# The 32 rest rows of a mixture-of-experts down product: float32 from the raw weights, in four column tiles

## The chip, the cores and the metric

One core of one Trainium2 chip runs the whole program in one launch. The metric is the device time of one execution in microseconds (us); lower is better.

## The reference, cut to what matters

The reference is one inference step of a two-layer decoder in float32 over 520 tokens (512 of a prompt, 8 samples): a token mixer, then a channel mixer. The channel mixer of layer 0 is a dense SwiGLU; that of layer 1 sends each token to the best two of eight experts and adds their outputs by weight:

```python
def swiglu(h, wg, wu, wd):
    return (jax.nn.silu(h @ wg) * (h @ wu)) @ wd

def moe_swiglu(h, router_w, wg, wu, wd):
    ...
    for e in range(N_EXPERTS):
        out = out + comb[..., e:e + 1] * swiglu(h, wg[e], wu[e], wd[e]).astype(jnp.float32)
```

An expert has wg and wu of 1024 x 1408 and wd of 1408 x 1024. The change is in the product with wd, the down product.

## The kernel before, in words

**Work and tiles.** Weights come from HBM in slabs of 128 x 1024 float32 (512 KB). The experts are done in passes: a pass takes up to CAP = 160 tokens of one expert, and this input needs 8 passes, run in a hardware loop (`expert_pass`, in the code of each engine). The 1408 hidden features of an expert are FE_TILES = 11 tiles of 128. A tile f needs a gate slab, an up slab and a down slab, 33 slabs a pass (S_JOB). The order is written by hand: gate(f), up(f), down(f - 1), and `down_slab(f)` says which slab of the pass is the down slab of tile f.

**The split.** Products are kept near float32 accuracy by splitting each operand into a high and a low part in the format float32r: ACT writes w_hi from the raw slab (`split_hi`, L859), DVE writes w_lo = raw - w_hi (`split_lo`, L1247), and PE multiplies high by high, high by low and low by high. w_hi and w_lo have SPL = 3 places each, so the split of slab n waits until PE has done slab n - 3 (semaphore slab_done). Raw slabs have RAW_ALL = 11 places in a ring (`raw_slab`, `place`). SP asks for the next slab of a place when the slab before it in that place has been split: `split_whole(slab_before(n), j)` waits for DVE's lo_ready (L624). SP's loads go out strictly in order.

**A tile on each engine.** PE does the gate and up products (L2339, 320 columns: high and low part of the inputs; L2341, 160 columns). DVE sums the two halves of the gate product (gsum, L1884), ACT applies the sigmoid (msig, L1175), DVE multiplies (ma, L1888), sums the up product (usum, L1894) and multiplies again (L1896): ma is the activation, 128 features x 160 tokens. ACT rounds it to the high part (L1181, L1159), and DVE subtracts to get the low part, in two pieces (`lo_of_act`, L1924). Between these steps ACT and DVE do the three splits of the tile, in an order written by hand.

**The down product** (`down`, L2345) has the tokens as its stationary side: the 128 main tokens in six matmuls of 512 columns (L2353) into banks 4 and 5 of PSUM, and the REST = 32 remaining tokens in four matmuls of 512 columns (L2359) into banks 6 and 7. For these the stationary side has 64 columns, 32 low and 32 high parts beside each other, so that the output has 64 rows, of which rows 0 to 31 and 32 to 63 have yet to be added. Sums run over all 11 tiles in PSUM.

**The end of a pass.** DVE copies the main rows out (L1912), ACT the 64 rest rows (L1189), both into yt; POOL stores yt to the table token_slots in HBM (`store_y`): the main rows, then 32 rest rows, and after these have landed the other 32 with an adding DMA. A small POOL instruction (L817) between them makes the order sure. After the last pass DVE adds the two parts instead (`add_rest`, L1919), POOL stores them, and five gathers by token (`rows_back`, L827) bring the outputs back for the last norm. POOL also loads the tokens of the next pass (`load_rows`: the main rows and four pieces of the rest rows, L788).

**Float32 without a split.** The helper `exact` (L1995) multiplies plain float32 operands; its matmuls have line 1997.

Of the kernel before, what the change touches and what calls it, by code (L numbers as in the profile page):

```python
# [21 lines left out]
P = 128  # L22
# [134 lines left out]
def decoder(nc, slabs, x_in, vectors, if_bias, gate_w, pool_w, consts, ml_m0, ml_n0, ml_C0,  # L157
# [193 lines left out]
    usum = sb("usum", [P, CAP], where=moe)  # L351
    msig = sb("msig", [P, CAP], where=moe)
    ma = sb("ma", [P, 2, CAP], where=moe)
    ma_parts = sb("ma_parts", [P, 2, 2 * CAP], F32R, where=moe)
    moe.close()

    loaded = sem("loaded")
# [83 lines left out]

    rst_cleared = sem("rst_cleared")
    y_main, tail_table = sem("y_main"), sem("tail_table")
    rest_stored = sem("rest_stored")
    y_copied, y_added, y_stored, all_stored = (sem(n) for n in ("y_copied", "y_added", "y_stored", "all_stored"))
    first_in = [sem(f"first_in{i}") for i in range(5)]
    second_in = [sem(f"second_in{i}") for i in range(5)]
    last_stored = sem("last_stored")
# [54 lines left out]
    def split_whole(n, j=0):  # L503

        return lo_ready, rests(n, j)

    def out_ps(o):
        return ps[:, 2 * (o % 2):2 * (o % 2) + 2, 0:HALF]
# [75 lines left out]
    @block.sync  # L584
    def _(sp):
        sp.dma_start(vec[:], vectors).then_inc(vectors_in, 16)
        def load(n):
            if n >= MOE0 + RAW:
                sp.wait_ge(slab_done, ROUTER + 1)
            elif n >= RAW:  # L590
                sp.wait_ge(*split_whole(slab_before(n)))
            sp.dma_start(raw_slab(n), slab_source(n)).then_inc(arrived[place(n)], 16)

            l, i = divmod(n - 6 - Z_MO, LAYER1)
            if 0 <= i < N_GATES:
                sp.wait_ge(*evac(l * O_LAYER1 + Z_MO + i))
                sp.dma_start(gates_kept[l, i], sq[:, i % 2]).then_inc(gate_stored[i % 2], 16)


        turns_from = S_MIX + 2 * FF_REST  # L600
        for i in range(2):
            half = slice(i * KT // 2, (i + 1) * KT // 2)
            sp.dma_start(x[:, half], x_in[:, half]).then_inc(x_in_half[i], 16)
            load(i)
        sp.dma_start(con[:], consts).then_inc(loaded, 16)
        sp.dma_start(ifb[:], if_bias).then_inc(loaded, 16)
        for n in range(2, turns_from):
            load(n)
        with sp.Fori(0, FF_TURNS) as j:
            for n in range(turns_from, turns_from + FF_TURN):  # L610
                sp.wait_ge(*split_whole(slab_before(n), j))
                sp.dma_start(raw_slab(n), slabs[bass.ds(j * FF_TURN + n, 1)].rearrange(
                    "o p k c -> p (o k) c")).then_inc(arrived[place(n)], 16)
        for n in range(turns_from + FF_TURNS * FF_TURN, MOE0 + RAW_ALL):
            load(n)
        sp.wait_ge(rt.sem, rt.after("tables"))
        passes_sp = sp.value_load(jt[:, NJ:NJ + 1], min_val=E, max_val=PASSES)
        with sp.Fori(0, passes_sp) as j:
            own = sp.value_load(jt[:, bass.ds(j, 1)], min_val=0, max_val=(E - 1) * S_JOB)
            after = sp.value_load(jt[:, bass.ds(j + 1, 1)], min_val=0, max_val=(E - 1) * S_JOB)  # L620
            for i in range(RAW_ALL, S_JOB + RAW_ALL):
                n = MOE0 + i
                first = own + n if i < S_JOB else after + (n - S_JOB)
                sp.wait_ge(*split_whole(slab_before(n), j))  # L624
                sp.dma_start(raw_slab(n),
                             slabs[bass.ds(first, 1)].rearrange("o p k c -> p (o k) c")).then_inc(
                                 arrived[place(n)], 16)
        for i in range(5):
            sp.wait_ge(fin_out, i + 1)
            cols = slice(P * i, P * i + tile_rows(i))  # L630
            sp.dma_start(y_out[:, :, cols], x[:, :, cols]).then_inc(st_y, 16)
        sp.wait_ge(st_y, 80)
        sp.wait_ge(st_keep, 16)
# [3 lines left out]
    def _(pool):  # L637
# [169 lines left out]
        def store_y(j, landed):  # L807

            pool.wait_ge(y_main, j + 2)
            pool.wait_ge(rst_cleared, j + 1)  # L810
            pool.dma_start(slots[bass.ds(j * CAP, P)], yt[:, 0]).then_inc(landed, 16)
            rest = slots[bass.ds(j * CAP + P, REST)]
            if landed is y_stored:
                pool.wait_ge(y_copied, j + 2)
                pool.dma_start(rest, yt[0:REST, 1]).then_inc(rest_stored, 16)
                pool.wait_ge(rest_stored, j * 16 + 16)
                nc.gpsimd.tensor_tensor(rst[0:1, 1:2], rst[0:1, 0:1], rst[0:1, 0:1],  # L817
                                        ALU.add).then_inc(rst_cleared, 1)
                pool.dma_start(rest, yt[REST:2 * REST, 1], accum_op=ALU.add).then_inc(landed, 16)
            else:  # L820
                pool.wait_ge(y_added, 1)
                pool.dma_start(rest, yt[0:REST, 1]).then_inc(landed, 16)

        def rows_back(to, k, i, landed):

# [8 lines left out]
            store_y(j, y_stored)  # L834
        pool.wait_ge(gathered, last * 2 + 2)
        load_rows(last * CAP + CAP)
        def stored(value, n):

            pool.wait_ge(y_stored, value)
            pool.wait_ge(rst_cleared, last + 1)  # L840
            nc.gpsimd.tensor_tensor(rst[0:1, 0:1], rst[0:1, 0:1], rst[0:1, 0:1], ALU.add).then_inc(all_stored, 1)
            pool.wait_ge(all_stored, n)

        stored(last * 32 + 16, 1)
        for i in range(5):
            rows_back(first, 0, i, first_in)
        store_y(last, last_stored)
        pool.wait_ge(last_stored, 32)
        for i in range(5):
            rows_back(second, 1, i, second_in)  # L850

# [1 line left out]
    def _(act):  # L853
# [297 lines left out]
        def first_tile(j):  # L1151

            s0, f0 = MOE0, j * FE_TILES
            split_hi(s0 + 3, j)
            act.wait_ge(m_sum, f0 + 1)
            nc.scalar.activation(msig[:], gsum[:], ACT.Sigmoid).then_inc(m_sig, 1)
            split_hi(s0 + down_slab(0), j)
            act.wait_ge(m_act, f0 + 1)
            nc.scalar.activation(ma_parts[:, 0, 0:CAP], ma[:, 0], ACT.Copy).then_inc(m_hi, 1)  # L1159
            split_hi(s0 + down_slab(0) + 1, j)  # L1160

        def other_tiles(j):
# [6 lines left out]
            for f in range(1, FE_TILES):  # L1169
# [8 lines left out]
                if f < last:  # L1178
                    split_hi(s0 + down_slab(f - 1) + 2, j)
                act.wait_ge(m_act, f0 + (f + 1))  # L1180
                nc.scalar.activation(ma_parts[:, f % 2, 0:CAP], ma[:, f % 2], ACT.Copy).then_inc(m_hi, 1)  # L1181
            split_hi(s0 + down_slab(last - 1) + 2, j)
            gathered_hi(j + 1, 1)
            gathered_hi(j + 1, 0)
            split_hi(s0 + down_slab(last) + 2, j)
            split_hi(s0 + 2, j + 1)
            act.wait_ge(slab_done, j * S_JOB + (s0 + S_JOB))
            act.wait_ge(y_stored, j * 32 + 16)
            nc.scalar.activation(yt[0:2 * REST, 1].rearrange("p (a d) -> p a d", a=2), ps[0:2 * REST, 6:8],  # L1189
                                 ACT.Copy).then_inc(y_copied, 1)  # L1190

        def last_norm():

# [45 lines left out]
    def _(dve):  # L1239
# [636 lines left out]
        def expert_pass(j):  # L1876
# [31 lines left out]
            gathered_lo(j + 1, 0)  # L1908
            split_lo(s0 + down_slab(last) + 2, j)
            dve.wait_ge(slab_done, j * S_JOB + (s0 + S_JOB))  # L1910
            dve.wait_ge(y_stored, j * 32 + 16)
            nc.vector.tensor_copy(yt[:, 0].rearrange("p (a d) -> p a d", a=2), ps[:, 4:6]).then_inc(y_main, 1)  # L1912
            split_lo(s0 + 2, j + 1)

        def add_rest(n):

            dve.wait_ge(y_copied, n)
            rest_rows = yt[0:REST, 1].rearrange("p (a d) -> p a d", a=2)
            tt_op(rest_rows, rest_rows, ps[REST:2 * REST, 6:8], ALU.add).then_inc(y_added, 1)  # L1919

        def lo_of_act(f, f0):
            dve.wait_ge(m_hi, f0 + (f + 1))
            for cols, lo_at in ((slice(0, P), CAP + REST), (slice(P, CAP), CAP)):
                tt_op(ma_parts[:, f % 2, lo_at:lo_at + cols.stop - cols.start], ma[:, f % 2, cols],  # L1924
                      ma_parts[:, f % 2, cols].bitcast(F32), ALU.subtract).then_inc(m_lo, 1)

        def last_norm():

# [39 lines left out]
        for l in range(DEPTH):  # L1968
# [13 lines left out]
            else:  # L1982
# [2 lines left out]
                shares_end()  # L1985
                with dve.Fori(0, passes_dve) as j:
                    expert_pass(j)
                add_rest(passes_dve + 1)
        last_norm()

    @block.tensor
    def _(pe):
# [335 lines left out]
        def expert_pass(j):  # L2328
# [16 lines left out]
            def down(f):  # L2345

                s = down_slab(f)
                slab_ready_of(j, s)
                pe.wait_ge(m_lo, 2 * (f0 + (f + 1)))
                parts, slot_n = ma_parts[:, f % 2], (s0 + s) % SPL  # L2350
                for a, (at, w) in enumerate(((0, w_hi), (0, w_lo), (CAP + REST, w_hi))):
                    for hf_ in range(2):
                        mm(ps[:, 4 + hf_], parts[:, at:at + P], w[:, slot_n, 4 * hf_:4 * hf_ + 4],  # L2353
                           start=f == 0 and a == 0, stop=f == FE_TILES - 1 and a == 2)
                if f == 0:
                    pe.wait_ge(y_copied, j + 1)
                for a, w in enumerate((w_hi, w_lo)):
                    for hf_ in range(2):
                        ins = mm(ps[0:2 * REST, 6 + hf_], parts[:, P:CAP + REST],  # L2359
                                 w[:, slot_n, 4 * hf_:4 * hf_ + 4],  # L2360
                                 start=f == 0 and a == 0, stop=f == FE_TILES - 1 and a == 1)
                ins.then_inc(slab_done, 1)

            for f in range(FE_TILES):
# [187 lines left out]
```

## Time and profile before

| | |
|---|---|
| median of 3 runs | 2068.82 us (2068.78 to 2068.99) |
| span of the profiled execution | 2067.5 us |
| the profiled execution's own time, taken as the median | 2068.8 us, so 1.3 us around the span |
| PE busy | 2023.6 us, 98% of the span, 15539 matmuls |
| PE weight loads busy | 1940.5 us, 94% |
| DVE, ACT, POOL busy | 63%, 41%, 11% |
| expert passes | 8 of 73.3 us, from about 1450 to 2035 us |

A group of instructions in the profile has the line, engine, operation, tiles written and read, and count, then its busy time and the mean of one. Matmuls are pipelined, so the mean of one is longer than the distance between two; distances are read from starts in the timeline. PEld is the weight load of a matmul.

### The profile page before, as it was taken

The page shows a single profiled execution, that of the slowest core. Times are in us where ns is not written, and L with a number is a line of the kernel's source. Part 1 is how long each engine was busy: PE and PEld are TensorE (multiplying, and loading weights), DVE is VectorE, ACT ScalarE, POOL GpSimd, SP SyncE. Part 2 cuts the span into 40 slices and gives each one's busy share as a digit, 9 for nine tenths or more (in the row PEclk, how much of TensorE's full clock was granted, in tenths as well). Part 3 has the DMA queues.
Part 4 walks back from the last instruction along what each step waited for, and adds up shares of the span by engine and source line. Part 5 has one row for each costly group of instructions (what it writes and reads, how often), then busy time and mean ns, then how long its engine had stood idle before and what let it go on. Part 6 is the DMA issues. An engine that isn't in the chain of part 4 may idle for free.

```text
span 2067.5 us, 38778 instructions
## 1 busy us (share of the span) xinstructions
PE 2023.6 (98%) x15539; PEld 1940.5 (94%) x15539; DVE 1302.8 (63%) x1978; ACT 844.1 (41%) x1211; POOL 225.3 (11%) x364
## 2 busy tenths in 40 slices
PE   7999999999999999999999999999999999999995
PEld 7999999999999999999999999999889888888885
DVE  5564556675555553344655476667888888888887
ACT  4412323443433222233223225434555555555554
POOL 0002431010000000000014311101100000000021
PEclk9999999999999999999999999999999999999997
DMA  5233347567222323222253385634887888788785
GB/s 187 82 107 116 109 175 268 165 187 285 93 92 83 98 91 97 92 87 88 62 165 108 98 301 187 182 108 149 294 259 253 254 261 262 246 259 260 244 304 174
DMA packets 110417, 358.45 MB, mean 173 GB/s; under 512 B 14488, under 2 KB 18656, under 8 KB 110024
## 3 DMA queue, kind: packets, MB, share of 16 engines
q1 hardware_dynamic: 88472, 282.13, 42.2%
q0 software_dynamic: 21824, 74.58, 11.1%
q8 instruction: 92, 1.51, 0.3%
q14 instruction: 29, 0.24, 0.0%
HBM read 309.91 MB, written 47.20 MB: 173 GB/s over the span
## 4 chain that ended last, share of the span: by engine, by line
PE 93%; DVE 3%; ACT 2%; issue 1%; DMA 1%; POOL 0%; ACTq 0%; SPq 0%; DVEq 0%; POOLq 0%
PE ps L2003 60%; PE ps L2339 11%; PE ps L1997 7%; PE ps L2353 5%; PE ps L2341 5%; PE ps L2359 3%; ACT w_hi L859 2%; DVE w_lo L1247 1%; DMA raw<-slabs 0%; PE ps L2262 0%; DVE gsum L1884 0%; DMA second<-token_slots,order 0%; DVE h_lo L1256 0%; PE ps L2270 0%; DVE rs L1266 0%
## 5 line engine op out<-in xcount | busy, mean ns | idle before, releaser
L1247 DVE TENSOR_TENSOR w_lo<-raw,w_hi 128x1024 fp32r<-128x1024 f32 x320 | 395.9, 1237 | 265.3 <-ACT w_hi L859 262.5
L2003 PE MATMUL ps<-h_hi,w_hi 128*128 128x260 f32 x2544 | 524.5, 287 | 14.9 <-DVE h_lo L1256 13.7
L2003 PE MATMUL ps<-h_hi,w_lo 128*128 128x260 f32 x2544 | 513.0, 283 | 0.0
L2003 PE MATMUL ps<-h_lo,w_hi 128*128 128x260 f32 x2544 | 512.1, 283 | 0.0
L859 ACT ACTIVATE w_hi<-raw 128x1024 fp32r<-128x1024 f32 x320 | 335.5, 1053 | 382.7 <-PE ps L2003 374.9
L2003 PEld LDWEIGHTS ps<-h_hi,w_hi 128*128 128x128 f32 x2544 | 395.1, 189 | 20.1 <-DVE w_lo L1247 13.7
L2003 PEld LDWEIGHTS ps<-h_hi,w_lo 128*128 128x128 f32 x2544 | 392.6, 189 | 0.0
L2003 PEld LDWEIGHTS ps<-h_lo,w_hi 128*128 128x128 f32 x2544 | 392.3, 189 | 0.0
L2339 PE MATMUL ps<-hg,w_hi 128*128 128x320 f32 x1408 | 368.8, 345 | 3.5 <-DVE w_lo L1247 2.6
L2341 PE MATMUL ps<-hg,w_lo 128*128 128x160 f32 x1408 | 333.6, 237 | 0.0
L2339 PEld LDWEIGHTS ps<-hg,w_hi 128*128 128x128 f32 x1408 | 264.3, 188 | 14.5 <-DVE w_lo L1247 6.5
L2341 PEld LDWEIGHTS ps<-hg,w_lo 128*128 128x128 f32 x1408 | 268.7, 191 | 3.3
L1247 DVE TENSOR_TENSOR w_lo<-raw_more,w_hi 128x1024 fp32r<-128x1024 f32 x168 | 205.4, 1223 | 39.0 <-ACT w_hi L859 38.3
L859 ACT ACTIVATE w_hi<-raw_more 128x1024 fp32r<-128x1024 f32 x168 | 174.0, 1049 | 9.5 <-PE ps L2341 8.3
L2353 PE MATMUL ps<-w_hi,ma_parts 128*128 128x512 f32 x352 | 114.9, 408 | 3.0 <-DVE w_lo L1247 3.0
L1175 ACT ACTIVATE msig<-gsum 128x160 f32<-128x160 f32 x80 | 27.0, 338 | 135.3 <-DVE gsum L1884 135.3
L2003 PE MATMUL ps<-br_lo,w_hi 128*128 128x260 f32 x384 | 77.3, 283 | 0.0
L2003 PE MATMUL ps<-br_hi,w_hi 128*128 128x260 f32 x384 | 77.1, 282 | 0.0
L2003 PE MATMUL ps<-br_hi,w_lo 128*128 128x260 f32 x384 | 77.0, 282 | 0.0
L2003 PE MATMUL ps<-a_hi,w_hi 128*128 128x260 f32 x352 | 71.0, 283 | 0.0
L2003 PE MATMUL ps<-a_hi,w_lo 128*128 128x260 f32 x352 | 70.8, 282 | 0.0
L2353 PEld LDWEIGHTS ps<-w_hi,ma_parts 128*128 128x128 f32 x352 | 59.4, 188 | 12.1 <-issue 4.4
(387 smaller groups left out, 2656.8 us busy)
## 6 DMA issues: line engine op xcount, KB each, us to landing
raw<-slabs SPq DMA_DIRECT2D x321, 512.0 KB, 3.9
raw_more<-slabs SPq DMA_DIRECT2D x175, 512.0 KB, 4.5
gates_kept<-sq SPq DMA_DIRECT2D x64, 260.0 KB, 2.3
gs<-gates_kept POOLq DMA_DIRECT2D x64, 260.0 KB, 3.6
token_slots<-zeros POOLq DMA_DIRECT2D x1, 9600.0 KB, 35.0
Cs<-ml_C POOLq DMA_DIRECT2D x8, 512.0 KB, 6.9
kb<-mlstm_key_query_rows POOLq DMA_DIRECT2D x8, 512.0 KB, 7.7
qb<-mlstm_key_query_rows POOLq DMA_DIRECT2D x8, 512.0 KB, 9.0
```

Of the source, the lines that this page charges most:

```text
L859: nc.scalar.activation(w_hi[:, n % SPL], raw_slab(n), ACT.Copy).then_inc(hi_ready, 1)
L1175: nc.scalar.activation(msig[:], gsum[:], ACT.Sigmoid).then_inc(m_sig, 1)
L1247: tt_op(w_lo[:, n % SPL], raw_slab(n), w_hi[:, n % SPL].bitcast(F32), ALU.subtract).then_inc(lo_ready, 1)
L1997: return mm(out, a, b, start=start, stop=stop, skip_group_check=True)
L2003: ins = mm(out[:, hf], wgt_part[:, slot, tile], in_part[:, kk, HALF * hf:HALF * (hf + 1)], start=first and not ends and in_part is in_hi, ...
L2339: mm(out[:, 0:2 * CAP], w_hi[:, (s0 + s) % SPL, kk], hg[:, kk], start=kk == 0, stop=False, skip_group_check=True)
L2341: ins = mm(out[:, 0:CAP], w_lo[:, (s0 + s) % SPL, kk], hg[:, kk, 0:CAP], start=False, stop=kk == KT - 1, skip_group_check=True)
L2353: mm(ps[:, 4 + hf_], parts[:, at:at + P], w[:, slot_n, 4 * hf_:4 * hf_ + 4], start=f == 0 and a == 0, stop=f == FE_TILES - 1 and a == 2)
L2359: ins = mm(ps[0:2 * REST, 6 + hf_], parts[:, P:CAP + REST], w[:, slot_n, 4 * hf_:4 * hf_ + 4], start=f == 0 and a == 0, stop=f == FE_TILES ...
```

## The change

The rest rows no longer go through float32r parts. For each down product PE makes four plain float32 matmuls (`exact`) with the 32 rest columns of ma as the stationary side and a quarter of the raw slab's columns, 256, as the moving side. Quarter b goes to rows 32b to 32b + 31 of bank 6, which is a strip of 32 columns of the array. So the output is complete, and its four quarters stand under each other.

With this, ACT and DVE make the high and low part of the 128 main tokens alone; ACT's copy at the end of a pass is 128 x 256 in place of 64 x 1024; POOL stores the rest rows in four DMAs of 32 x 256 with no adding DMA, no wait between and no clearing step; DVE's last addition goes. As PE reads the raw slab of a down product, SP waits for PE's slab_done in place of DVE's lo_ready before it loads over that slab (`raw_free`).

```diff
-    ma_parts = sb("ma_parts", [P, 2, 2 * CAP], F32R, where=moe)
+    ma_parts = sb("ma_parts", [P, 2, 2 * P], F32R, where=moe)
...
+    def raw_free(n, j):
+
+        down = any((n - MOE0) % S_JOB == down_slab(f) for f in range(FE_TILES))
+        return (slab_done, rests(n, j)) if down else split_whole(n, j)
...
-                sp.wait_ge(*split_whole(slab_before(n), j))
+                sp.wait_ge(*raw_free(slab_before(n), j))
...
             pool.wait_ge(y_main, j + 2)
-            pool.wait_ge(rst_cleared, j + 1)
             pool.dma_start(slots[bass.ds(j * CAP, P)], yt[:, 0]).then_inc(landed, 16)
-            rest = slots[bass.ds(j * CAP + P, REST)]
-            if landed is y_stored:
-                pool.wait_ge(y_copied, j + 2)
-                pool.dma_start(rest, yt[0:REST, 1]).then_inc(rest_stored, 16)
-                pool.wait_ge(rest_stored, j * 16 + 16)
-                nc.gpsimd.tensor_tensor(rst[0:1, 1:2], rst[0:1, 0:1], rst[0:1, 0:1],
-                                        ALU.add).then_inc(rst_cleared, 1)
-                pool.dma_start(rest, yt[REST:2 * REST, 1], accum_op=ALU.add).then_inc(landed, 16)
-            else:
-                pool.wait_ge(y_added, 1)
-                pool.dma_start(rest, yt[0:REST, 1]).then_inc(landed, 16)
+            pool.wait_ge(y_copied, j + 2)
+            for b in range(4):
+                pool.dma_start(slots[bass.ds(j * CAP + P, REST), D // 4 * b:D // 4 * (b + 1)],
+                               yt[REST * b:REST * (b + 1), 1, 0:D // 4]).then_inc(landed, 16)
...
-                nc.scalar.activation(ma_parts[:, f % 2, 0:CAP], ma[:, f % 2], ACT.Copy).then_inc(m_hi, 1)
+                nc.scalar.activation(ma_parts[:, f % 2, 0:P], ma[:, f % 2, 0:P], ACT.Copy).then_inc(m_hi, 1)
...
-            nc.scalar.activation(yt[0:2 * REST, 1].rearrange("p (a d) -> p a d", a=2), ps[0:2 * REST, 6:8],
-                                 ACT.Copy).then_inc(y_copied, 1)
+            nc.scalar.activation(yt[:, 1, 0:D // 4], ps[:, 6, 0:D // 4], ACT.Copy).then_inc(y_copied, 1)
...
-            for cols, lo_at in ((slice(0, P), CAP + REST), (slice(P, CAP), CAP)):
-                tt_op(ma_parts[:, f % 2, lo_at:lo_at + cols.stop - cols.start], ma[:, f % 2, cols],
-                      ma_parts[:, f % 2, cols].bitcast(F32), ALU.subtract).then_inc(m_lo, 1)
+            tt_op(ma_parts[:, f % 2, P:2 * P], ma[:, f % 2, 0:P], ma_parts[:, f % 2, 0:P].bitcast(F32),
+                  ALU.subtract).then_inc(m_lo, 1)
...
-                add_rest(passes_dve + 1)
...
-                for a, w in enumerate((w_hi, w_lo)):
-                    for hf_ in range(2):
-                        ins = mm(ps[0:2 * REST, 6 + hf_], parts[:, P:CAP + REST],
-                                 w[:, slot_n, 4 * hf_:4 * hf_ + 4],
-                                 start=f == 0 and a == 0, stop=f == FE_TILES - 1 and a == 1)
+                rest = ma[:, f % 2, P:CAP]
+                for b in range(4):
+                    ins = exact(ps[REST * b:REST * (b + 1), 6, 0:D // 4], rest,
+                                raw_slab(s0 + s)[:, 2 * b:2 * b + 2], f == 0, f == FE_TILES - 1)
                 ins.then_inc(slab_done, 1)
```

Left out are the counts of the semaphores that follow from this (y_stored counts 80 a pass in place of 32, m_lo one a tile in place of two) and the definitions of those that are no longer used.

## Rows read from the trace of the kernel before

**Rows 1.** The page: its first line, and the chain that ended last by engine.

```profile
span 2067.5 us, 38778 instructions
...
PE 93%; DVE 3%; ACT 2%; issue 1%; DMA 1%; POOL 0%; ACTq 0%; SPq 0%; DVEq 0%; POOLq 0%
```

**Rows 2.** Windows, one expert pass: stretch, length, busy PE, PEld, DVE, ACT, POOL, clock, DMA, GB/s.

```profile
1594.16:1667.50 73.34, 72.66 (x475) 64.89 (x475) 61.04 (x104) 42.14 (x61) 4.66 (x9) 1.00 0.80 256
```

**Rows 3.** Timeline of PE, one tile turn: start, length, engine, line, operation.

```profile
1502.01 0.67 PE L2353 MATMUL ps<-w_hi,ma_parts 128*128 128x512 f32 x2
...
1503.45 0.63 PE L2359 MATMUL ps<-w_hi,ma_parts 128*64 128x512 f32 x2
...
1504.38 0.31 PE L2339 MATMUL ps<-hg,w_hi 128*128 128x320 f32 x1
...
1508.48 0.67 PE L2353 MATMUL ps<-w_hi,ma_parts 128*128 128x512 f32 x2
```

**Rows 4.** Groups by line and shape, PE: the rest rows' matmuls by w_hi.

```profile
L2359 PE MATMUL ps<-w_hi,ma_parts 128*64 128x512 f32 x176 | 55.0, 394 | 0.0
```

**Rows 5.** Timeline of DVE in mid pass, and one split of ACT there.

```profile
1559.51 0.39 DVE L1924 TENSOR_TENSOR ma_parts<-ma,ma_parts 128x128 fp32r<-128x128 f32 x2
1559.82 1.22 DVE L1247 TENSOR_TENSOR w_lo<-raw_more,w_hi 128x1024 fp32r<-128x1024 f32 x1
1560.96 0.48 DVE L1884 TENSOR_REDUCE gsum<-ps 128x160 f32<-128x320 f32 x1
...
1562.79 1.23 DVE L1247 TENSOR_TENSOR w_lo<-raw_more,w_hi 128x1024 fp32r<-128x1024 f32 x1 [0.62 <-ACT w_hi L859]
...
1567.28 0.48 DVE L1884 TENSOR_REDUCE gsum<-ps 128x160 f32<-128x320 f32 x1
...
1558.74 1.04 ACT L859 ACTIVATE w_hi<-raw_more 128x1024 fp32r<-128x1024 f32 x1
```

**Rows 6.** Waits in the expert passes: engine, line, waited for; us in total, times, longest.

```profile
DVE usum L1894 <- PE ps L2341: 5.2, 8, 0.7
...
PE ps L2353 <- DVE w_lo L1247: 3.0, 8, 0.4
PE ps L2339 <- DVE w_lo L1247: 2.6, 8, 0.3
```

**Rows 7.** Float32 matmuls of 256 columns: group by shape, and four in a row (timeline).

```profile
L1997 PE MATMUL ps<-gvt,gkt 128*128 128x256 f32 x32 | 8.2, 380 | 0.0
...
104.17 1.03 PE L1997 MATMUL ps<-gvt,gkt 128*128 128x256 f32 x4
```

**Rows 8.** Timeline of PE and PEld at the last of the token squares.

```profile
1424.72 0.19 PEld L1997 LDWEIGHTS ps<-con,rs 128*128 128x128 f32 x1
...
1424.84 0.19 PEld L1997 LDWEIGHTS ps<-con,rs 128*128 128x128 f32 x1
...
1425.04 0.10 PEld L1997 LDWEIGHTS ps<-con,rs 128*8 128x8 f32 x2
...
1424.87 0.25 PE L1997 MATMUL ps<-con,rs 128*128 128x1 f32 x1
```

**Rows 9.** Groups by line and shape: DVE's low part, ACT's copies.

```profile
L1924 DVE TENSOR_TENSOR ma_parts<-ma,ma_parts 128x128 fp32r<-128x128 f32 x88 | 25.0, 285 | 3.2 <-ACT ma_parts L1181 3.2
...
L1189 ACT ACTIVATE yt<-ps 64x1024 f32<-64x1024 f32 x8 | 8.0, 1000 | 0.0
L1123 ACT ACTIVATE hg<-ps 128x256 fp32r<-128x256 f32 x8 | 3.0, 374 | 0.0
```

**Rows 10.** Chain of waits in order of time: the rest matmuls of the down slab above.

```profile
1563.99 0.93 PE ps L2359 x4
```

**Rows 11.** DMA issues of the expert passes: count, KB each, median us to landing.

```profile
raw_more<-slabs SPq DMA_DIRECT2D x167, 512.0 KB, 4.5
```

**Rows 12.** POOL's issues: last main store, four rest loads (timeline); last rest store (chain).

```profile
2036.20 0.61 POOL L811 DMA_DIRECT2D token_slots<-yt  x1 [50.89 <-DVE yt L1912]
...
1463.60 2.24 POOL L788 DMA_DIRECT2D rest_in<-token_slots  x4
...
2038.38 2.20 DMA token_slots<-yt
```

More of the change, by code:

```diff
@@ L443, in decoder @@
     y_main, tail_table = sem("y_main"), sem("tail_table")
-    rest_stored = sem("rest_stored")
-    y_copied, y_added, y_stored, all_stored = (sem(n) for n in ("y_copied", "y_added", "y_stored", "all_stored"))
+    y_copied, y_stored, all_stored = sem("y_copied"), sem("y_stored"), sem("all_stored")
     first_in = [sem(f"first_in{i}") for i in range(5)]
@@ L836, in _ @@
         load_rows(last * CAP + CAP)
[L837 to L844, printed above, removed]
+        pool.wait_ge(rst_cleared, 1)
+        pool.wait_ge(y_stored, last * 80 + 16)
+        nc.gpsimd.tensor_tensor(rst[0:1, 0:1], rst[0:1, 0:1], rst[0:1, 0:1], ALU.add).then_inc(all_stored, 1)
+        pool.wait_ge(all_stored, 1)
         for i in range(5):
@@ L847, in _ @@
         store_y(last, last_stored)
-        pool.wait_ge(last_stored, 32)
+        pool.wait_ge(last_stored, 80)
         for i in range(5):
@@ L1158, in first_tile @@
             act.wait_ge(m_act, f0 + 1)
-            nc.scalar.activation(ma_parts[:, 0, 0:CAP], ma[:, 0], ACT.Copy).then_inc(m_hi, 1)
+            nc.scalar.activation(ma_parts[:, 0, 0:P], ma[:, 0, 0:P], ACT.Copy).then_inc(m_hi, 1)
             split_hi(s0 + down_slab(0) + 1, j)
@@ L1187, in other_tiles @@
             act.wait_ge(slab_done, j * S_JOB + (s0 + S_JOB))
-            act.wait_ge(y_stored, j * 32 + 16)
-            nc.scalar.activation(yt[0:2 * REST, 1].rearrange("p (a d) -> p a d", a=2), ps[0:2 * REST, 6:8],
-                                 ACT.Copy).then_inc(y_copied, 1)
+            act.wait_ge(y_stored, j * 80 + 16)
+            nc.scalar.activation(yt[:, 1, 0:D // 4], ps[:, 6, 0:D // 4], ACT.Copy).then_inc(y_copied, 1)
         def last_norm():
@@ L1910, in expert_pass @@
             dve.wait_ge(slab_done, j * S_JOB + (s0 + S_JOB))
-            dve.wait_ge(y_stored, j * 32 + 16)
+            dve.wait_ge(y_stored, j * 80 + 16)
             nc.vector.tensor_copy(yt[:, 0].rearrange("p (a d) -> p a d", a=2), ps[:, 4:6]).then_inc(y_main, 1)
             split_lo(s0 + 2, j + 1)
[L1915 to L1919, printed above, removed]
         def lo_of_act(f, f0):
             dve.wait_ge(m_hi, f0 + (f + 1))
-            for cols, lo_at in ((slice(0, P), CAP + REST), (slice(P, CAP), CAP)):
-                tt_op(ma_parts[:, f % 2, lo_at:lo_at + cols.stop - cols.start], ma[:, f % 2, cols],
-                      ma_parts[:, f % 2, cols].bitcast(F32), ALU.subtract).then_inc(m_lo, 1)
+            tt_op(ma_parts[:, f % 2, P:2 * P], ma[:, f % 2, 0:P], ma_parts[:, f % 2, 0:P].bitcast(F32),
+                  ALU.subtract).then_inc(m_lo, 1)
         def last_norm():
@@ L2348, in down @@
                 slab_ready_of(j, s)
-                pe.wait_ge(m_lo, 2 * (f0 + (f + 1)))
+                pe.wait_ge(m_lo, f0 + (f + 1))
                 parts, slot_n = ma_parts[:, f % 2], (s0 + s) % SPL
-                for a, (at, w) in enumerate(((0, w_hi), (0, w_lo), (CAP + REST, w_hi))):
+                for a, (at, w) in enumerate(((0, w_hi), (0, w_lo), (P, w_hi))):
                     for hf_ in range(2):
```

## The prediction

> **What bounds the kernel now.** I read the page first: PE stands on 93% of the chain that ended last [rows 1]. A share of the whole span proves little for one stage, so I then cut four whole expert passes out with the windows view: each lasts 73.33 us (one stands in the rows, the other three agree within 0.02 us), PE is busy 72.66 of it at full granted clock, so it idles 0.67 us in a pass; DVE has 61 us of work, ACT 42, the DMA engines are 80% busy [rows 2]. The reader is to see that every pass is paced by PE and that no other engine is near it by its sum. The timeline of PE prices the pieces [rows 3]: a tile turn is 6.47 us (the first matmul of one down product at 1502.01, of the next at 1508.48), and in it the 32 rest rows take 0.93 us: four matmuls of 512 columns, from 1503.45 to the next gate product at 1504.38, 0.2325 us each. There are 8 passes of 11 down products (176 rest matmuls by w_hi, two for each, and as many by w_lo [rows 4]), so all rest work is 88 x 0.93 = 82 us.
>
> Then I asked how far DVE is behind PE, because sums hide waits. Its own timeline shows a loop that doesn't wait for PE: from one sum of a gate product at 1560.96 to the next at 1567.28 are 6.32 us, in which it idles only for ACT, 0.62 us before a split among others [rows 5]. So the second bound lies only 0.15 us per tile under the first. In the waits view of the passes DVE waits for PE in one place, 5.2 us over 8 of them, 0.65 us in a pass [rows 6].
>
> **The change part by part.**
>
> *PE, removed:* 0.93 us per down product.
>
> *PE, added:* four float32 matmuls of 256 columns. In the trace such a matmul is two instructions, each with a weight load of its own: line 2080 calls 16 of them and the row has 32 [rows 7]. Four such instructions in a row took 1.03 us and one alone 0.38, so each further one costs (1.03 - 0.38) / 3 = 0.217 us [rows 7]. Eight of them in line are 1.74 us. How much of it overlaps between column tiles no row shows, as nothing in the kernel before puts different work into neighbouring strips of the array. Bounds: nothing overlaps, 8 x 0.217 = 1.74 us; all four strips run at once, and only the pair of a strip is in line, 2 x 0.217 = 0.43 us. I take a value between: instructions stand in the order tile 0 first half, tile 0 second half, tile 1 first half, and so on. The second half wants the strip that the first still streams through, so it waits; if starts stay in program order, as they do in every row of PE's timeline, tile 1 can't start until then, and only the second half of one tile overlaps with the first half of the next. That is 8 - 3 = 5 steps, 1.09 us.
>
> *PE, the change of shape:* the array goes from 128 columns to strips of 32 and back at every down product. One place of the trace goes from 128 to few columns, the last of the token squares: weight loads come 0.11 us apart (1424.72, 1424.84), so the next was due at 1424.95, and the first with 8 columns starts at 1425.04, 0.09 us late, while the matmul before it was still under way (1424.87 + 0.25 = 1425.12) [rows 8]. The way back is not shown; I take 0.11 us, one weight load of 128 columns that can't hide, so 0.20 us both ways. Bounds: 0, and 2 x 0.25 us, a whole matmul leaving the array each time.
>
> The Trainium skill ("TensorEngine Tiling (Array Packing)", Key Properties) says that a change of the tiling mode drains the engine. The row agrees only in part: 0.09 us, not the 0.25 of a full drain. With full drains the forecast below would be 2121.
>
> *Sum on PE:* 1.09 + 0.20 - 0.93 = +0.36 us per down product, 3.9 us per pass. From it goes the 0.67 us that PE now idles: those waits are for DVE's splits early in a pass [rows 6], and a later PE with a slightly faster DVE fills them. Left: 3.2 us x 8 passes = +26 us.
>
> *DVE:* the subtraction for the rest part goes. The pair took 0.39 us on the timeline, the first alone 0.285 [rows 5, 9], so a tile gets 0.10 us shorter. With PE slower this lies beside its work: nothing. If PE gets faster, it counts (below).
>
> *ACT:* the copy of the rest rows shrinks from 64x1024, 1.00 us, to 128x256, by the nearest row 0.37 [rows 9]. It stands at the head of a pass, where the next split it delays is needed only after a DVE sum; nothing.
>
> *Loads:* SP now waits for a down product where it waited for the split of its slab. The split of a down slab (DVE at 1559.82) ends at 1561.0, its product on PE (rest matmuls from 1563.99 for 0.93) at 1564.9, so this request and the two loads behind it on SP go out up to 3.9 us later [rows 5, 10]. ACT converts the slab of that place one turn of 11 slabs later, 11/3 x 6.47 = 23.7 us after 1558.74, at 1582.4 [rows 5]. With 4.5 us to landing and three slabs of 512 KB at 256 GB/s (6.1 us) all are there by 1575.5 [rows 2, 11]: nothing, with 7 us of cover. Were that gone, ACT would show waits for DMA on the raw slabs.
>
> *POOL:* per pass four rest stores of 0.56 us each (as four rest loads take 2.24 [rows 12]) instead of a store, a wait for it, a clearing step and an adding store. What waits for them is the copy one pass later: nothing. *At the end* it is on the path. Now: main store at 2036.20 for 0.61, then POOL waits for DVE's addition; the rest store starts at 2038.38 and its data have landed 2.20 later [rows 12]. After: four issues of 0.56 from 2036.81, the last at 2038.5; landing with the same 2.20 gives 2040.7 against 2040.6: +0.1.
>
> *Base:* the profiled span is 2067.5 us, the median of the runs 2068.8; I add to the median, taking the 1.3 us around the span as unchanged. Forecast 2068.8 + 26 = 2095 us. Its own bounds: no cost of the shape change, (0.16 x 11 - 0.67) x 8 = +8, 2077; the full one, +52, 2121.
>
> **The rivals.**
>
> *All four strips at once* (faster). Then the rest costs 0.43 + 0.20 = 0.63, PE is 0.30 us shorter per down product, 3.3 per pass. But DVE stops it: what a pass can lose is the 0.65 us that DVE now waits and the 0.10 saved on each of 11 tiles, 1.8 us; x 8 = 14, so 2054. At best 9 tiles at 6.22 instead of 6.47, 2.2 a pass, 2051. It decides at three steps of 0.217 or fewer (0.65 + 0.20 < 0.93). For it speaks that the four strips share no output; against it that PE's rows are in order everywhere. The Trainium skill ("TensorEngine Tiling (Array Packing)", Theoretical Speedup) gives up to 4x for at most 32 stationary columns; by that rule this rival is the outcome. No row of the kernel before shows the factor.
>
> *No overlap* (the change doesn't do what it says). The rest is 1.74 + 0.20, +1.01 per down product, 11.1 per pass less 0.67, x 8 = +83: 2152; with no cost of the shape change 2134. For it: no row shows two strips at work together.
>
> *It cancels*: all four at once, but 0.5 us of draining, so 0.93 for 0.93: within 4 us of now.
>
> **How the numbers follow.** In-order pairs 0.50 (2095); all at once 0.27 (2054); no overlap 0.18 (2152); cancels 0.05 (2068). A measurement of this kernel can tell about 0.2%, 4 us, from no change. Faster 0.27, same 0.06 (the last case and a little of the first), slower 0.67. The range runs from the all-at-once case, 2052, up to the cheaper end of no overlap, 2136; it leaves out most of that case and the best of the other. Forecast alone: 2077 to 2121.
>
> **What would show it.** The first start of a rest matmul to the next gate product: 0.6, 1.3 or 1.9 us tells the three apart. The starts of the eight instructions: second half of a strip and first half of the next together, in five steps, in my case; the first weight load of the strips and the first 128-column one after them each about 0.1 us late. Passes of 76.5 us with PE idle near zero in my case; of 71.5 with PE waiting for DVE's w_lo in the faster one. The forecast is wrong if the strips don't wait for each other's pairs, if none overlap, or if ACT waits for raw slabs.

## The result and the profile after

The changed kernel takes 2057.03 us (median of four runs, 2056.41 to 2057.57; the profiled one 2057.02) against 2068.82 us: a ratio of 0.9937 [0.9922, 0.9953]. It is 11.8 us faster where 26 us slower was forecast.

The page of the changed kernel: its first line, and the chain that ended last by engine.

```profile
span 2055.4 us, 39427 instructions
...
PE 89%; DVE 5%; ACT 3%; issue 3%; DMA 1%; POOL 0%; ACTq 0%; SPq 0%; DVEq 0%; POOLq 0%
```

PE's share of the chain fell from 93% to 89% and DVE's rose from 3% to 5% [rows 1]: PE no longer sets the pace alone. One expert pass in the windows view, with the columns of [rows 2]:

```profile
1516.73:1588.45 71.72, 70.53 (x518) 59.78 (x518) 60.14 (x93) 40.62 (x62) 5.13 (x10) 1.00 0.73 260
```

The length of a pass is read from starts, as the 73.33 us in [rows 2] is the width of the window that was asked for. The first main matmul of a down product in the first and in the eighth pass starts at 1455.53 and 1968.40 before, at 1455.78 and 1957.84 now: 73.27 and 71.72 us a pass, 1.55 shorter, and 8 x 1.55 = 12.4 us. PE's idle time in a pass rose from 0.68 to 1.19 us, so its work fell by 1.55 + 0.51 = 2.06 us, of which 0.51 went back into waiting. The clock is full in both.

The rest of the sum: from the first gate product to the end of the last down product are 586.4 us before and 574.0 now, also 12.4. That gate product starts 0.25 us later now and the end behind the last down product is 0.07 longer, which leaves the 12.1 between the spans; the medians are 11.8 apart.

Timeline of PE, changed kernel, from the first matmul of one down product to the first of the next:

```profile
1560.49 0.66 PE L2336 MATMUL ps<-w_hi,ma_parts 128*128 128x512 f32 x2
...
1562.01 0.64 PE L1980 MATMUL ps<-raw_more,ma 128*32 128x256 f32 x8
...
1566.78 0.66 PE L2336 MATMUL ps<-w_hi,ma_parts 128*128 128x512 f32 x2
...
1502.89 0.42 PE L1980 MATMUL ps<-raw,ma 128*32 128x256 f32 x4
```

The tile turn went from 6.47 [rows 3] to 6.29 us. The third row holds all eight rest instructions. The last row is the same block of an earlier tile in a window that closes at 1503.00: four of the eight began by then, within 0.02 us of each other, since one alone lasts 0.40 (the single one of two_strips_one_by_one below) and the four end 0.42 after the first began. They did not go in five steps.

Timeline of DVE, changed kernel, one tile of its loop:

```profile
1546.88 0.48 DVE L1875 TENSOR_REDUCE gsum<-ps 128x160 f32<-128x320 f32 x1
...
1551.75 0.28 DVE L1908 TENSOR_TENSOR ma_parts<-ma,ma_parts 128x128 fp32r<-128x128 f32 x1
1552.03 1.23 DVE L1238 TENSOR_TENSOR w_lo<-raw_more,w_hi 128x1024 fp32r<-128x1024 f32 x1
1553.17 0.48 DVE L1875 TENSOR_REDUCE gsum<-ps 128x160 f32<-128x320 f32 x1
```

From sum to sum are 6.29 us (6.32 in [rows 5]). PE and DVE now turn at the same pace, and rows can't say which of two equal paces holds the other: that took experiments. Where PE still waits in a pass is plain from its timeline, early in a pass, and from the waits of the passes (us in total, times, longest):

```profile
1534.50 0.73 PE L2336 MATMUL ps<-w_hi,ma_parts 128*128 128x512 f32 x2 [0.51 <-DVE w_lo L1238]
1537.40 0.42 PE L2322 MATMUL ps<-hg,w_hi 128*128 128x320 f32 x1 [0.68 <-DVE w_lo L1238]
...
PE ps L2322 <- DVE w_lo L1238: 5.4, 8, 0.7
PE ps L2336 <- DVE w_lo L1238: 4.1, 8, 0.6
```

These are the two waits of [rows 6], 0.36 and 0.32 us a pass before, now 0.51 and 0.68. DVE's wait for PE of 5.2 us there has no row any more.

In some executions of several kernels here, the one before included, TensorE was granted 1.2 GHz instead of 2.4 for some 24 us around the start of the first pass and the whole took about 10 us longer; three of the profiles below (dve_twice, split_first, two_strips_one_by_one) are such, so of these only lengths within later passes are read.

### The profile page after: what moved, and what is told of

It reads as the page before. It is cut to its first block, busy times and chain, and to the rows that moved or that the text cites. A ratio compares the mean times of both kernels' runs of the same rounds, so it can differ in the third digit from the quotient of the medians.

```text
span 2055.4 us, 39427 instructions
## 1 busy us (share of the span) xinstructions
PE 2006.7 (98%) x15891; PEld 1900.3 (92%) x15891; DVE 1295.2 (63%) x1889; ACT 832.3 (40%) x1211; POOL 226.5 (11%) x374
## 4 chain that ended last, share of the span: by engine, by line
PE 89%; DVE 5%; ACT 3%; issue 3%; DMA 1%; POOL 0%; ACTq 0%; SPq 0%; DVEq 0%; POOLq 0%
PE ps L1986 60%; PE ps L2322 10%; PE ps L1980 8%; PE ps L2336 4%; PE ps L2324 4%; ACT w_hi L851 2%; DVE w_lo L1238 2%; DVE gsum L1875 1%; DMA raw<-slabs 0%; PE ps L2245 0%; DVE usum L1885 0%; DMA second<-token_slots,order 0%; DVE h_lo L1247 0%; PE ps L2253 0%; DVE rs L1257 0%
## 5 line engine op out<-in xcount | busy, mean ns | idle before, releaser
L2322 PE MATMUL ps<-hg,w_hi 128*128 128x320 f32 x1408 | 376.0, 350 | 6.4 <-DVE w_lo L1238 5.4
```

Of the source, the lines that this page charges most:

```text
L2322: mm(out[:, 0:2 * CAP], w_hi[:, (s0 + s) % SPL, kk], hg[:, kk], start=kk == 0, stop=False, skip_group_check=True)
```

## The experiments

All times are medians; ratios are to the kernel before on the same chip. The first three ask how many steps the rest products take. Each keeps their number and size and changes only the strips in which they stand.

**one_strip**: all four quarters in strip 0.

```diff
-ins = exact(ps[REST * b:REST * (b + 1), 6, 0:D // 4], rest, raw..., f == 0, f == FE_TILES - 1)
+ins = exact(ps[0:REST, 6 + b // 2, D // 4 * (b % 2):D // 4 * (b % 2 + 1)], rest, raw..., f == 0 and b % 2 == 0, f == FE_TILES - 1)
```

> The kernel after, but all four quarters of a rest product go to the same strip of the array (rows 0 to 31 of banks 6 and 7); the same eight float32 instructions, ACT's copy is 32x1024. Theory (the strips run at the same time, and that is the gain): eight steps of 0.217 us in line instead of two, 1.74 for 0.43, so a rest block is 1.30 us longer, 14.3 us a pass less up to 0.75 us of PE's waits that this fills: 8 x 13.6 to 14.3 = +108 to +114, 2165 to 2171 us. Rival (the gain is from DVE, ACT and POOL doing less, the strips overlap little): near 2057 us, and at most 2060.

**two_strips_in_turn** and **two_strips_one_by_one**: two quarters to each of two strips, in alternation, or one strip after the other with the order (0, 1, 2, 3) in the same lines.

```diff
-for b in range(4):
-    ins = exact(ps[REST * b:REST * (b + 1), 6, 0:D // 4], ...)
+for b in (0, 2, 1, 3):
+    ins = exact(ps[REST * (b // 2):REST * (b // 2 + 1), 6 + b % 2, 0:D // 4], ...)
```

> The kernel after with two strips: quarters 0 and 1 in strip 0, 2 and 3 in strip 1, issued in the order 0, 2, 1, 3. Theory (a strip is held up only by its own matmuls): four steps of 0.217 us for each strip, 0.87 instead of 0.43 us, +0.43 us per down product, 8 x (4.8 less 0 to 0.75) = +32 to +38, 2089 to 2095 us. Rival (a matmul never starts before one that is ahead of it in the program, as the prediction had it): five steps, 1.09 us, +52 to +57, 2109 to 2114 us.

> The same two strips, issued in the order 0, 1, 2, 3, so that the four instructions of strip 0 all stand ahead of those of strip 1. Theory (a strip is held up only by its own matmuls, however many of another strip's stand ahead): the same 2089 to 2095 us, and both strips' first matmuls start within some 10 ns. If PE looks ahead only over the one or two instructions that it passed over in the kernel after, the second strip starts late and the time lies between. Rival (program order): seven steps, 1.52 us, +90 to +96, 2147 to 2153 us.

Measured: 2156.16 us for one strip (1.0422 [1.0401, 1.0443]), 2086.18 for two in turn (1.0084 [1.0063, 1.0104]), and 2086.7 for two one by one in its run without the slow start (2092.0 as the median of both). The rest blocks on PE's timeline, one_strip:

```profile
1563.90 1.91 PE L1981 MATMUL ps<-raw,ma 128*32 128x256 f32 x8
```

two_strips_in_turn:

```profile
1553.52 1.06 PE L1982 MATMUL ps<-raw,ma 128*32 128x256 f32 x8
```

two_strips_one_by_one, the same block in windows that close at 1564.25, at 1564.45 and behind it:

```profile
1564.24 0.40 PE L1982 MATMUL ps<-raw,ma 128*32 128x256 f32 x1
...
1564.24 0.42 PE L1982 MATMUL ps<-raw,ma 128*32 128x256 f32 x2
...
1564.24 1.06 PE L1982 MATMUL ps<-raw,ma 128*32 128x256 f32 x8
```

The block lasts 0.64, 1.06 and 1.91 us with four, two and one strips, that is two, four and eight steps of (1.06 - 0.64) / 2 = 0.21 and (1.91 - 1.06) / 4 = 0.21 us; the tile turns, 6.29, 6.70 and 7.57, say the same (0.21 and 0.22 a step). The price of a step was right, the count was not. The third kernel decides why. In the order of the calls strip 0's four instructions all stand ahead of strip 1's first, and in that order the block would need seven steps. It takes four: by 1564.45 two instructions had begun, 0.02 us apart, though one strip can begin only one within that time. The second is strip 1's, ahead of three of strip 0's. So instructions of different strips start out of program order here; only within a strip do they queue.

One strip came 9 us under the lower end of what was written down, and two strips 3 us. The first two tile turns of a pass hold PE's waits: they are 6.95 and 7.11 us in the changed kernel against 6.29 for the next. With one strip PE waits nowhere in a pass and they are 7.57 like the others, so a slower PE fills 1.5 us a pass where 0.75 was allowed for: 6 of the 9 us. With two strips they stay at 6.95 and 7.11.

**dve_twice**: the one subtraction left in DVE's loop is done twice, and PE waits for both, to see whether DVE sets the pace.

```diff
-tt_op(ma_parts[:, f % 2, P:2 * P], ma[:, f % 2, 0:P], ...).then_inc(m_lo, 1)
+for at in (P, 2 * P):
+    tt_op(ma_parts[:, f % 2, at:at + P], ma[:, f % 2, 0:P], ...).then_inc(m_lo, 1)
```

> The kernel after, and DVE does the subtraction for the 128 main tokens twice (the second into a place that nothing reads), so that its loop is 0.27 us per tile longer and PE's work is the same. Theory (in the kernel after DVE's loop of 6.29 us and PE's tile of 6.28 us bind together): 9 to 10 tiles of 11 grow by 0.27, 2.4 to 2.7 us a pass, +20 to +22, 2077 to 2079 us. Rival (PE alone sets the time, DVE has slack): 2057 us.

Measured: 2064.72 us (0.9974 [0.9964, 0.9985]), between the two. DVE's timeline:

```profile
1558.62 0.48 DVE L1875 TENSOR_REDUCE gsum<-ps 128x160 f32<-128x320 f32 x1
...
1563.50 0.49 DVE L1909 TENSOR_TENSOR ma_parts<-ma,ma_parts 128x128 fp32r<-128x128 f32 x2
1563.90 1.22 DVE L1238 TENSOR_TENSOR w_lo<-raw_more,w_hi 128x1024 fp32r<-128x1024 f32 x1
1565.04 0.48 DVE L1875 TENSOR_REDUCE gsum<-ps 128x160 f32<-128x320 f32 x1
```

The loop grew by 0.13 us, to 6.42, PE's tile turn with it (6.41 to 6.43), and the pass from 71.72 to 72.64: DVE's loop, which idles for ACT alone, does bound the kernel. The size missed because a duration was taken for a price. What counts is the distance to the next start: 0.40 us behind the pair (1563.50 to 1563.90), 0.28 behind the single one (1551.75 to 1552.03 above).

**before_late_loads**: the kernel before, with the later loads of the change alone.

```diff
-sp.wait_ge(*split_whole(slab_before(n), j))
+sp.wait_ge(*raw_free(slab_before(n), j))
```

> The kernel before with one part of the change alone: SP waits for PE's down product, not for its split, before it loads over a down slab. Theory (the ring of 11 places covers it): 2068.8 us, within 0.1%, and no wait of ACT for a raw slab. Rival (the later loads cost something that the change then pays too): slower by 2 us or more, with ACT waiting for DMA.

Measured: 2069.29 us (1.0009 [0.9994, 1.0023]), the pass 73.28 in the mean (73.27 before), and no wait of ACT for a load in the passes. The later loads cost nothing that can be told.

**split_first**: the changed kernel, with one split of a tile's gate slab moved ahead of the sigmoid on ACT and right behind gsum on DVE. This shortens DVE's loop, which idles 0.62 us for that split.

```diff
+if f > 1:
+    split_hi(s0 + gate_slab(f) + 3, j)
 act.wait_ge(m_sum, f0 + (f + 1))
...
-if f > 1:
-    split_hi(s0 + gate_slab(f) + 3, j)
...
+elif 1 < f < last:
+    split_lo(s0 + gate_slab(f) + 3, j)
 dve.wait_ge(m_sig, f0 + (f + 1))
...
-elif 1 < f < last:
-    split_lo(s0 + gate_slab(f) + 3, j)
```

> The kernel after with another order on ACT and DVE: the split of the next gate slab goes ahead of the sigmoid (ACT) and right behind the gate sum (DVE), so that DVE no longer waits 0.62 us for it; the same work. Its loop then needs about 5.8 us per tile. Theory (PE's tile of 6.28 us binds as much as DVE's loop of 6.29): only PE's waits early in a pass go, some 0.75 us, 8 x 0.75 = -6, 2051 us, tiles stay at 6.28. Rival (DVE alone binds and PE has slack in every tile): tiles get up to 0.4 us shorter, 2030 us or less.

Measured: 2051.01 us (0.9921 [0.9905, 0.9937]), the pass 70.93. PE's timeline, from one down product to the next:

```profile
1563.03 0.67 PE L2336 MATMUL ps<-w_hi,ma_parts 128*128 128x512 f32 x2
1563.53 0.63 PE L2336 MATMUL ps<-w_lo,ma_parts 128*128 128x512 f32 x2
1563.99 0.62 PE L2336 MATMUL ps<-w_hi,ma_parts 128*128 128x512 f32 x2
1564.54 0.64 PE L1980 MATMUL ps<-raw_more,ma 128*32 128x256 f32 x8
1565.11 0.42 PE L2322 MATMUL ps<-hg,w_hi 128*128 128x320 f32 x1
1565.37 0.24 PE L2324 MATMUL ps<-hg,w_lo 128*128 128x160 f32 x1
...
1569.31 0.67 PE L2336 MATMUL ps<-w_hi,ma_parts 128*128 128x512 f32 x2
```

The wait of 0.68 us a pass is gone, the one of 0.51 stays, and the tile turn is still 6.28: with DVE out of the way PE's own turn is as long. **before_split_first** is the same reordering of the kernel before.

> The kernel before with the new order of the splits alone. Theory (PE's tile of 6.46 us is the bound there and DVE's loop of 6.32 is under it): only PE's waits of 0.36 and 0.32 us early in a pass can go, 8 x 0.3 to 0.7, 2063 to 2066 us. Rival (DVE's loop was the bound before too, and the column tiles gave little): about 2051 us, the time of split_first.

Measured: 2064.67 us (0.998 [0.996, 0.9999]). The tile turn on PE is 6.47 as before:

```profile
1556.28 0.67 PE L2353 MATMUL ps<-w_hi,ma_parts 128*128 128x512 f32 x2
...
1562.75 0.67 PE L2353 MATMUL ps<-w_hi,ma_parts 128*128 128x512 f32 x2
```

So the 11.8 us are not had from DVE's order alone: PE did hold the kernel before.

**rest_left_out** skips the rest products of all tiles but the first (`if f > 0: break` ahead of the call), so the 32 rest rows hold one tile's part only; **rest_left_out_split_first** adds the reordering.

> The kernel after with the rest rows' products left out for all tiles but the first of a pass (so the rest rows of the output are not the reference's); everything else stays. PE's tile alone would be 5.54 us. Theory (DVE's loop of 6.29 us binds beside PE): the tiles in the middle of a pass stay at 6.29 us, and only the two down products at its end, where PE sets the pace, give their 0.75 us each: 8 x 0.75 to 1.5, 2045 to 2051 us. Rival (PE alone sets the time): 8 x 10 x 0.745 = -60, 1997 us.

> The same left out, with the split ahead of the sigmoid (split_first). Theory: DVE's loop, no longer the bound in split_first, shows its own length of some 5.8 us per tile, as PE needs only 5.54: against split_first 0.5 us for 8 to 9 tiles and 0.75 to 1.5 at the end of a pass, 5 to 6 us a pass, 2003 to 2011 us. Rival (what bound the tiles is something else, a load or POOL): no faster than rest_left_out.

Measured: 2056.73 us (0.9938 [0.9919, 0.9958]) for the first. To do without nearly all of the rest work saves nothing that can be told over doing it in four strips (0.9937), where 6 to 12 us were expected. PE's timeline of it, and its waits:

```profile
1553.72 0.67 PE L2336 MATMUL ps<-w_hi,ma_parts 128*128 128x512 f32 x2
...
1555.82 0.42 PE L2322 MATMUL ps<-hg,w_hi 128*128 128x320 f32 x1 [0.50 <-DVE w_lo L1238]
...
1560.02 0.67 PE L2336 MATMUL ps<-w_hi,ma_parts 128*128 128x512 f32 x2
...
PE ps L2322 <- DVE w_lo L1238: 38.4, 64, 1.3
PE ps L2322 <- DVE hg L1711: 7.2, 7, 1.0
```

The turn stays 6.30, and PE stands 0.5 us in this one for DVE's low parts, 0.6 in the mean of 64. At the end of a pass the two last down products begin 1.96 us apart instead of 2.55, which is of the kind that was expected; but as the last row shows, PE then stands 1.0 us at the head of a pass until DVE has its inputs, hg, ready, and that takes most of it back. This and split_first together show two separate bounds that happen to agree, DVE's loop at 6.29 and PE's turn at 6.28. With both relieved: 2003.63 us (0.9682 [0.9663, 0.9701]). PE's timeline there:

```profile
1549.71 0.66 PE L2336 MATMUL ps<-w_hi,ma_parts 128*128 128x512 f32 x2
...
1555.23 0.67 PE L2336 MATMUL ps<-w_hi,ma_parts 128*128 128x512 f32 x2
...
1560.77 0.66 PE L2336 MATMUL ps<-w_hi,ma_parts 128*128 128x512 f32 x2
```

A turn of 5.53, in the middle of a pass without a wait for DVE: it is PE's own, not the DVE loop of 5.8 that was expected to show. The rest block's whole price is therefore 6.28 - 5.53 = 0.75 us, of which two steps are 0.43; the other 0.32 is the change of shape there and back.

The rows of split_first above tell the two ways apart. Into the strips: the block starts 0.55 us after the last pair of main matmuls, while the pairs are 0.46 apart, so 0.09 late. Back: the first gate product starts 0.57 us after the block, 0.14 more than two steps, and the next matmul follows 0.26 behind it instead of 0.15 (1504.38 to 1504.53 in the kernel before), 0.11 more. That is 0.09 there and about 0.25 back. In the kernel before, the rest matmuls with 64 columns show no such step: 0.93 us for four [rows 3], 1.44 for the six main ones.

**pairs**: the rest products of two tiles are done together, six changes of shape in a pass instead of eleven. It needs `ma` for four tiles and holds a raw slab for up to one tile longer. **pairs_split_first** adds the reordering.

```diff
+rests_now = [] if f % 2 == 0 and f < FE_TILES - 1 else [f - 1, f] if f % 2 else [f]
-for b in range(4):
-    ins = exact(..., rest, raw_slab(s0 + s)..., f == 0, f == FE_TILES - 1)
+for g_ in rests_now:
+    for b in range(4):
+        ins = exact(..., ma[:, g_ % 4, P:CAP], raw_slab(s0 + down_slab(g_))..., g_ == 0, g_ == FE_TILES - 1)
```

> The kernel after with the rest products of two tiles done together, right behind the main product of the second one (ma gets four buffers): the same matmuls, but 6 changes of the array's shape per pass instead of 11. The trace of the kernel after puts a change there and back at 0.35 us. Theory (DVE's loop of 6.29 us binds too): PE's 5 x 0.35 = 1.75 us per pass turn into waits for DVE, 2056 to 2057 us. Rival (PE alone sets the time): -14, 2043 us.

> Both of the last two edits. Theory (two bounds of the same height, so only lifting both helps): -6 for the waits and 8 x 1.75 = -14 for the changes of shape, 2037 us (2034 to 2043). If a change of shape costs nothing: 2051 us. If DVE's loop is still the bound: near 2051 us, with PE waiting for w_lo in every tile.

Measured: pairs 2061.86 us (0.9969 [0.9957, 0.998]), slower than the change alone, where the same was expected. DVE's loop stays 6.29, so a shorter PE gains nothing in mid pass; but at the end of a pass, where PE sets the pace, the two last down products begin 2.98 instead of 2.55 us apart, the two steps of the neighbour's rest being paid there, and that is the pass's 72.13 against 71.72. With DVE relieved: 2044.65 us (0.9882 [0.9868, 0.9896]), the fastest version that does the whole work, though 1.7 us past the upper end of what was expected. PE's timeline:

```profile
1546.95 0.66 PE L2339 MATMUL ps<-w_hi,ma_parts 128*128 128x512 f32 x2
...
1553.67 0.66 PE L2339 MATMUL ps<-w_hi,ma_parts 128*128 128x512 f32 x2
...
1559.20 0.67 PE L2339 MATMUL ps<-w_hi,ma_parts 128*128 128x512 f32 x2
```

Turns of 6.72 with a pair and 5.53 without, 6.125 in the mean. That is 0.16 us a tile under 6.285, half a change of shape, so a change there and back is worth 0.32 us; the two ways to it agree.

## Why the prediction was wrong, step by step

- **What bounds the kernel: right.** PE held it, with DVE close behind: before_split_first leaves the turn at 6.47, and the change moved it to 6.29. The four passes of 73.33 us were widths of windows, not measured lengths: by starts a pass is 73.20 to 73.39 us.
- **The five steps: this failed, and with it the sign.** The prediction had "if starts stay in program order, as they do in every row of PE's timeline, tile 1 can't start until then". Those rows hold only instructions that use the same columns of the array, and there order can't be told from a queue for the columns. The block runs in two steps, 0.43 us instead of 1.09. The Trainium skill ("TensorEngine Tiling (Array Packing)", Key Properties) has it that different tiles can load and multiply in parallel; by that rule the strips overlap freely, and the four starts within 0.02 us agree. The Trainium skill ("TensorE: Matmul & The Clock Gate", Part 3: Packing small matmuls) also has matmuls start and end in program order throughout; across strips the starts of two_strips_one_by_one differ, and the measurement decides.
- **The price of a step, 0.217 us: right**, 0.21 to 0.22 over three kernels.
- **The change of shape: mis-sized**, 0.32 to 0.33 us instead of 0.20, within its bounds of 0 and 0.5. The way in is the 0.09 read from [rows 8]; the way back, for which it had no row, is about 0.25 instead of 0.11. It makes the rest block 0.75 us, not the 0.63 of the faster rival.
- **PE's idle time that a slower PE fills: mis-sized.** By starts it was 1.2 us a pass, as the first two tile turns were 6.98 and 7.11 us against 6.46; the forecast took off 0.67.
- **DVE's saving: mis-sized**, 0.03 us a tile instead of 0.10. The row was there: in [rows 5] the next split starts 0.31 us behind the pair, and behind the single one it now starts 0.28 later. The forecast subtracted durations, 0.39 less 0.285, where only starts are spaced by what the engine needs.
- **The faster rival gave 2054 and its mechanism is what happened**: all strips at once, then held by DVE. Its sum is off in both terms, PE's turn 0.18 us shorter instead of 0.30, DVE's loop 0.03 instead of 0.10, and they end at the same 6.29. The 1.8 us of gain a pass was 1.55. With the measured 0.03 its sum for DVE, 0.65 + 11 x 0.03, would have allowed 1.0 us a pass, so that its time came within 3 us of the measured one is luck.
- **Later loads, nothing: right**, by before_late_loads. **ACT's copy and POOL's stores in the loop, nothing**: the balance of PE's busy and idle time above leaves no room for a cost; no run tried them alone. **The tail, +0.1 us**: from the last down product to the end are 33.97 us against 33.90, but that is luck. The stores alone are 0.7 us longer: their last data land 7.6 us after the end of the last down product (2021.45 to 2029.08, rows below), before 6.9 (2033.65 to 2040.58). The gathers and the last norm behind them made up for it; why was not followed.

```profile
2020.81 0.64 PE L1980 MATMUL ps<-raw_more,ma 128*32 128x256 f32 x8
...
2027.37 1.71 DMA token_slots<-yt
```

Two small things stay open: why the way back from the strips costs more than the way in, and why 64 columns show no such step.

## What to carry to other kernels

Before reading an order off a trace as a rule, ask whether any two neighbours in it could have run side by side; where none could, the order is no evidence and the bound from both sides should lead. Price an instruction of an in-order engine by the distance between starts, not by its length. And when two engines end at the same pace, relieve each alone and then both: here 6 us for DVE's order and nothing that can be told for the rest work, 53 us together, so a change worth nothing by itself may wait only for its partner.

## What the runs showed of the hardware that was not expected

Instructions in different column strips began within 0.02 us of each other although others of the first strip stood between them in the program, three of them in two_strips_one_by_one. Going from 128 columns to strips of 32 and back cost 0.32 to 0.33 us each time, 0.09 of it on the way in, so one larger group of strip products is cheaper than two small ones if PE is the bound. A second 128x128 subtraction behind a first, with nothing between, delays what follows by 0.12 us on DVE, while one alone lasts 0.285.
